# Latent attention on eight cores: two heads' early queries in one tile, sample-query products in one wide chain, inverse denominators spread by transposes

**Trace summary.** The page is one execution under the profiler, slowest core; times in us unless marked ns, Lnnn a source line. Parts: engine busy times, 40 slices in busy tenths (PEclk is TensorE's granted clock), DMA queues, the critical chain, the costliest instruction groups (busy, mean ns, idle before and its releaser), DMA issues.

```text
span 728.2 us, 11300 instructions; the slowest of 8 cores (714.6 to 728.2 us)
## 1 busy us (share of the span) xinstructions
PE 690.1 (95%) x4615; PEld 615.9 (85%) x4615; DVE 416.4 (57%) x667; ACT 312.4 (43%) x511; POOL 228.1 (31%) x195
## 2 busy tenths in 40 slices
PE   5988999999799989999999999998999989999996
PEld 5967776775469979999999999998999978888884
DVE  4675665653562675532334553534556654799983
ACT  5434354655432534333233334331223316897661
POOL 0752222212250597763237753106100022000000
PEclk9999799997699999999999999999999999999999
DMA  8602111143440478777775344309545549999950
GB/s 246 190 1 72 42 51 32 32 181 126 142 175 1 151 241 245 234 214 230 247 227 206 124 166 174 116 1 338 208 165 209 156 147 298 329 344 348 361 215 30
DMA packets 23678, 127.68 MB, mean 175 GB/s; under 512 B 3818, under 2 KB 4979, under 8 KB 11130
## 3 DMA queue, kind: packets, MB, share of 16 engines
q1 hardware_dynamic: 22858, 122.24, 49.6%
q0 software_dynamic: 768, 4.72, 1.9%
HBM read 123.19 MB, written 14.75 MB: 189 GB/s over the span
## 4 chain that ended last, share of the span: by engine, by line
PE 84%; DVE 8%; DMA 3%; ACT 2%; issue 2%; SPq 1%; DVEq 0%; ACTq 0%
PE ps L488 16%; PE ps L489 15%; PE ps L492 15%; PE ps L722 5%; PE ps L1109 4%; PE ps L1145 4%; PE ps L768 3%; PE ps L500 2%; PE ps L736 2%; PE ps L1113 2%; PE ps L1150 2%; PE ps L816 1%; PE ps L704 1%; DMA wraw<-in_w_uv 1%; DMA xT<-in_xT 1%
## 5 line engine op out<-in xcount | busy, mean ns | idle before, releaser
L2217 POOL TENSOR_TENSOR whl<-wraw,whl 128x512 fp32r<-128x512 f32 (+3 forms) x89 | 99.3, 1148 | 119.6 <-ACT whl L1898 119.6
L1898 ACT ACTIVATE whl<-wraw 128x2048 fp32r<-128x2048 f32 (+3 forms) x69 | 75.5, 1136 | 106.9 <-PE ps L492 54.4
L488 PE MATMUL ps<-hA,whl 128*128 128x258 f32 (+1 forms) x328 | 97.2, 297 | 3.4 <-DVE dq L1702 2.7
L489 PE MATMUL ps<-hA,whl 128*128 128x258 f32 (+1 forms) x328 | 96.3, 294 | 0.0
L492 PE MATMUL ps<-hA,whl 128*128 128x258 f32 (+1 forms) x328 | 95.5, 295 | 0.0
L488 PEld LDWEIGHTS ps<-hA,whl 128*128 128x128 f32 x328 | 62.7, 191 | 4.1 <-issue 3.0
L489 PEld LDWEIGHTS ps<-hA,whl 128*128 128x128 f32 x328 | 62.9, 192 | 0.0
L492 PEld LDWEIGHTS ps<-hA,whl 128*128 128x128 f32 x328 | 62.3, 192 | 0.0
L2217 POOL TENSOR_TENSOR whlB<-wraw,whlB 128x512 fp32r<-128x512 f32 x36 | 47.8, 1360 | 43.3 <-ACT whlB L1898 43.3
L1648 DVE TENSOR_TENSOR whl<-wraw,whl 128x2048 fp32r<-128x2048 f32 x20 | 45.8, 2290 | 18.0 <-ACT whl L1898 18.0
L1914 ACT ACTIVATE uT<-tmp 128x322 fp32r<-128x322 f32 x32 | 15.2, 474 | 75.7 <-DVE tmp L1388 75.7
(11 more groups left out here) (353 smaller groups left out, 1786.7 us busy)
## 6 DMA issues: line engine op xcount, KB each, us to landing
wraw<-in_w_up SPq DMA_DIRECT2D x20, 1024.0 KB, 7.2
wraw<-in_w_down SPq DMA_DIRECT2D x20, 1024.0 KB, 5.7
wraw<-in_w_qkv SPq DMA_DIRECT2D x18, 1024.0 KB, 5.3
out_ds<-in_state SPq DMA_DIRECT2D x18, 512.0 KB, 8.0
tail_w<-in_w_up SPq DMA_DIRECT2D x6, 1024.0 KB, 12.7
tail_h<-in_w_up SPq DMA_DIRECT2D x6, 1024.0 KB, 14.4
tail_h<-in_w_down SPq DMA_DIRECT2D x6, 1024.0 KB, 13.6
tail_w<-in_w_down SPq DMA_DIRECT2D x6, 1024.0 KB, 12.5
```

Of the source, the lines that this page charges most:

```text
L488: pe.matmul(ps[:, 2 * u + a, 0:w], hi(k), rhs(k, 0)[:, c], start=first, stop=False)
L489: pe.matmul(ps[:, 2 * u + a, 0:w], hi(k), rhs(k, 1)[:, c], start=False, stop=False)
L1898: ins = act.activation(dst(0), src, ACT.Copy)
L2217: ins = pool.tensor_tensor(dst[..., c], src[..., c], hi[..., c].bitcast(F32), ALU.subtract)
```

**Timings so far.**

| | before |
|---|---|
| median of 3 runs | 728.37 us |
| profiled execution, span of the slowest core | 728.2 us |
| PE busy (TensorE matmul) | 690.1 us, 95% |
| DVE busy (VectorE) | 416.4 us, 57% |
| ACT busy (ScalarE) | 312.4 us, 43% |
| chain that ended last | PE 84%, DVE 8%, DMA 3%, ACT 2% |

**Task.**

```python
q = (rmsnorm(x @ w_dq, g_q) @ w_uq).reshape(B, T, 16, 64 + 32)      # 16 heads
c_kv = rmsnorm((x @ w_dkv)[..., :256], g_kv); k_pe = rope(kv_a[..., 256:])
# prompt
k_nope = einsum("bsc,chn->bshn", c_kv, w_uk); v = einsum("bsc,chv->bshv", c_kv, w_uv)
s = (q_nope . k_nope + q_pe . k_pe) * scale, masked causally
o = softmax(s) @ v
# sample: one query against 4096 cached latents
q_lat = einsum("bthn,chn->bthc", q_nope, w_uk)
s_past = q_lat . ckv_past + q_pe . kpe_past
s_new = q_lat . c_kv + q_pe . k_pe
```

**Patch.** The early tile holds the 64 early queries of both heads on 128 rows, and so has one row reduction, one exponential and two full transposes in place of two, two and four smaller ones; the second matmul of its scores writes rows 64 to 127. Its scores are made one step earlier in the order. The projections write one bank each, in banks 6 and 7 by turns, and the keys of 512 tokens are one group of 512 columns in place of two of 256. The narrow products of the sample queries are replaced by one chain of 8 products of 256 columns in the last pair, over a block layout of the queries; VectorE transposes its result. VectorE writes each inverse denominator out 64 times, and two transposes and one product with a folded identity spread them. The copies of the dilated layer's last query are transposes in place of products.

```diff
+        PER_PAIR = 2 * NT - 1
+        def tile_of(n, a):
+            return PER_PAIR * (n // NT) + (2 * (n % NT) - 1 + a if n % NT else 0)
...
-                u = z_begin() if m < NT else z_begin(3, every=True)
+                if m < NT:
+                    bank = 2 * z_begin()
+                else:
+                    bank = project_bank(m)          # 6 + m % 2
+                    pe.wait_ge(tile_taken, tiles[0] - (0 if m < NT + 2 else 1))
...
-                    for a in range(2):
-                        out = ps[:, 2 * u + a, 0:2 * P]
-                        tok = slice(2 * a * P, 2 * (a + 1) * P)
-                        for k in range(2):
-                            pe.matmul(out, hi[:, k, :], ckvH[:, k, 0, tok], start=(k == 0), stop=False)
...
+                    for k in range(2):
+                        pe.matmul(ps[:, bank, :], hi[:, k, :], ckvH[:, k, 0, 0:NP], start=(k == 0), stop=False)
...
-            def latent_queries(p):
-                pe.wait_ge(wuk_in[p % 2], 16 * (p // 2 + 1))
-                pe.wait_ge(queries_kept, 2 * (p + 1))
-                for k in range(2):
-                    for a in range(2):
-                        h = 2 * p + a
-                        ins = pe.matmul(ps[:, 6 + k, LQ + h:LQ + h + 1], wuk_pair(p)[:, a, k * P:(k + 1) * P],
-                                        qS[0:NOPE, h, :], start=True, stop=True, skip_group_check=True)
+            def latent_queries():
+                pe.wait_ge(wuk_in, 16)
+                pe.wait_ge(queries_kept, H)
+                pe.wait_ge(tile_taken, tiles[0])
+                for p in range(H // 2):
+                    ins = pe.matmul(ps[:, 6, 0:KVL], query_rows[:, p].rearrange("p r h -> p (r h)"), wuk[:, p], start=(p == 0), stop=(p == H // 2 - 1))
...
             def scores(n):
-                if n >= 2:
-                    pe.wait_ge(probs_ready, 2 * (n - 1))
                 for a in range(2):
                     h = 2 * p + a
-                    ins = pe.matmul(ps[0:nq, 2 * (n % 2) + a, 0:(t + 1) * P], qh[...], kh[...], start=True, stop=True)
+                    s_ = tile_of(n, a) if n % NT else tile_of(n, 0)
+                    if s_ >= 4:
+                        pe.wait_ge(probs_ready, s_ - 3)
+                    rows_ = slice(0, P) if n % NT else slice(a * nq, (a + 1) * nq)
+                    ins = pe.matmul(ps[rows_, s_ % 4, 0:(t + 1) * P], qh[...], kh[...], start=True, stop=True, skip_group_check=True)
...
             def turn_first(n):
-                for a in range(2):
-                    for b in range(2):
-                        c = (2 * a + b) * EARLY_Q
-                        ins = pe.transpose(ps[:, 4, c:c + EARLY_Q], pr[0:EARLY_Q, n % 3, a, b * P:(b + 1) * P], ident[0:EARLY_Q, 0:EARLY_Q])
+                for b in range(2):
+                    ins = pe.transpose(ps[:, 4, b * P:(b + 1) * P], pr[:, n % 3, 0, b * P:(b + 1) * P], ident[:])
...
             def spread_den(p):
-                for i, (t, q0, nq) in enumerate(QTILES):
-                    for a in range(2):
-                        ins = pe.matmul(ps[a * VD:(a + 1) * VD, 4, q0:q0 + nq],
-                                        rdens[0:nq, 2 * i + a:2 * i + a + 1].to_broadcast([nq, VD]), ident[0:nq, 0:nq],
-                                        start=True, stop=True, skip_group_check=True)
+                pe.matmul(ps[:, 4, 0:EARLY_Q], rdens[:, 0, :], folded[:], start=True, stop=True, skip_group_check=True)
+                for i in range(1, NT):
+                    q0 = QTILES[i][1]
+                    ins = pe.transpose(ps[:, 4, q0:q0 + P], rdens[:, i, :], ident[:])
...
                 if i == 2 and p:
                     values(p - 1)
+                if i == 2 and n + 1 < NI:
+                    pe.wait_ge(tile_taken, tiles[0])
+                    pe.wait_ge(queries_kept, 2 * (p + 2))
+                    scores(n + 1)
+                if i == 2 and p:
                     spread_den(p - 1)
...
-                if i == 0 and n < NI:
-                    pe.wait_ge(tile_taken, tiles[0])
-                    latent_queries(p)
+                if n == NI - NT:
+                    latent_queries()
...
-                        ins = pe.matmul(ps[:, 2 * u, f * P:(f + 1) * P], dq[:, gi, f, TS - 1:TS].to_broadcast([P, P]), ident[:],
-                                        start=True, stop=True, skip_group_check=True)
+                        ins = pe.transpose(ps[:, 2 * u, f * P:(f + 1) * P], dq[:, gi, f, TS - 1:TS].to_broadcast([P, P]), ident[:])
...
+            dve.memset(query_rows, 0.0)
+            dve.memset(rdens[:], 0.0)
...
-                    dve.tensor_copy(qS[:, h, :], qh[:, h % 4, SMP:SMP + 1]).then_inc(queries_kept, 1)
+                    dve.tensor_copy(query_rows[step * NOPE:(step + 1) * NOPE, j, :, h], qh[0:NOPE, h % 4, SMP:SMP + 1].to_broadcast([NOPE, 4]))
+                    dve.tensor_copy(qS[64:96, h, :], qh[64:96, h % 4, SMP:SMP + 1]).then_inc(queries_kept, 1)
...
-                    dve.reciprocal(rdens[0:EARLY_Q, 0:2], dens[0:EARLY_Q, (p - 1) % 2, 0:2])
-                    dve.reciprocal(rdens[:, 2:], dens[:, (p - 1) % 2, 2:]).then_inc(reciprocal_ready, 1)
+                    for a in range(2):
+                        r = slice(a * EARLY_Q, (a + 1) * EARLY_Q)
+                        dve.reciprocal(rdens[r, 0, a * VD:(a + 1) * VD], dens[r, (p - 1) % 2, 0, :].to_broadcast([EARLY_Q, VD]))
+                    dve.reciprocal(rdens[:, 1:, :].rearrange("p i (a n) -> p (i a) n", a=2),
+                                   dens[:, (p - 1) % 2, 2:, :].to_broadcast([P, 4, VD])).then_inc(reciprocal_ready, 1)
```

More of the change, by code:

```diff
@@ L110, in program @@
         cx.close()
+        cx = ExitStack()
+        wuk_room = sb("wuk_room", [P, DT, 2, T], F32, cx)
+        cx.close()
         hA = sb("hA", [P, DT, 2, T], F32R)
@@ L130, in program @@
         nbs = sb("nbs", [P, 4], F32, cm)
-        dens = sb("dens", [P, 2, 2 * NT], F32, cm)
-        rdens = sb("rdens", [P, 2 * NT], F32, cm)
+        dens = sb("dens", [P, 2, 2 * NT, 1], F32, cm)
+        rdens = sb("rdens", [P, NT, P], F32, cm)
+        folded = sb("folded", [P, EARLY_Q], F32, cm)
         ckvT = sb("ckvT", [P, 2, T], F32, cm)
@@ L231, in program @@
         x1 = xT[:, :, REST + FIRST_OWN:REST + FIRST_OWN + TS]
-        wuk_pair = lambda p: sq[0:NOPE, p % 2, 0:2 * KVL].rearrange("p (a c) -> p a c", a=2)
+        wuk = wuk_room[:, :, :, TQ:TQ + P]
+        query_rows = sq[:].rearrange("p a n -> p (a n)")[:, 0:H // 2 * P].rearrange("p (j r h) -> p j r h", j=H // 2, r=4)
         wuv = KT_room[:, 2, 0:2 * H * VD].rearrange("p (k m) -> p k m", k=2)
-        qrep = sq[:].rearrange("p a n -> p (a n)")[:, 0:8 * H].rearrange("p (j h) -> p j h", j=8)
+        q_lat = rstd[:, REST:REST + KVL]
+        q_blocks = q_lat.rearrange("p (j h) -> p j h", j=8)
         prod = rstd[:, 0:3 * H].rearrange("p (k n) -> p k n", k=3)
@@ L304, in program @@
              "chunk_low_v", "latents_stored", "rows_stored", "states_copied", "own_normed", "heads_turned", "hidden_ready", "wide_used"))
-        wuk_in = [semaphore(f"wuk_in{i}") for i in range(2)]
+        wuk_in = semaphore("wuk_in")
         gather_in = [semaphore(f"gather_in{i}") for i in range(NG)]
@@ L322, in program, with heads_in @@
         TURN = {item: i for i, item in enumerate(turn_order())}
+        PER_PAIR = 2 * NT - 1
+        def tile_of(n, a):
+            return PER_PAIR * (n // NT) + (2 * (n % NT) - 1 + a if n % NT else 0)
+        def heads_in(n):
+            return range(2) if n % NT else range(1)
         def turned_at(n, a):
@@ L431, in program @@
         AHEAD = NT + 1
+        project_bank = lambda m: 6 + m % 2
         first_col = lambda gi: NEAR if gi == 0 else CLASS
@@ L682, in project @@
                     c = slice(step * P, (step + 1) * P)
-                    ins = whole(u, lambda k: hi[:, k, c], lambda k: lo[:, k, c], lambda k, hl: cqH[:, k, hl, :], range(3), QUERIES)
+                    for k in range(3):
+                        pe.matmul(ps[:, bank, 0:TQ], hi[:, k, c], cqH[:, k, 0, :], start=(k == 0), stop=False)
+                        pe.matmul(ps[:, bank, 0:TQ], hi[:, k, c], cqH[:, k, 1, :], start=False, stop=False)
+                        ins = pe.matmul(ps[:, bank, 0:TQ], lo[:, k, c], cqH[:, k, 0, :], start=False, stop=(k == 2))
                 else:
                     hi, lo = wparts(slot_[0], 3 * MC, 2, P)
-                    for a in range(2):
-                        out = ps[:, 2 * u + a, 0:2 * P]
-                        tok = slice(2 * a * P, 2 * (a + 1) * P)
-                        for k in range(2):
-                            pe.matmul(out, hi[:, k, :], ckvH[:, k, 0, tok], start=(k == 0), stop=False)
-                            pe.matmul(out, hi[:, k, :], ckvH[:, k, 1, tok], start=False, stop=False)
-                            ins = pe.matmul(out, lo[:, k, :], ckvH[:, k, 0, tok], start=False, stop=(k == 1))
+                    for k in range(2):
```

(113 more changed lines are left out.)

15 lines of the change are left out of this document (4 added, 11 removed).

**After the run.** Faster: a run takes 1.3% less time than it did.

The changed kernel takes 720.99 us (median of 5 executions, from 719.83 us), the kernel before 728.46 us (median of 5). The medians differ by 7.5 us. The ratio of the executions that are compared is 0.9874, with a 95% interval of 0.9844 to 0.9904: between 7 and 11 us faster. The cores of one execution differ as well: in the profiled execution of the kernel before they took from 714.6 us, at a mean granted clock of 0.987, to 728.2 us, at 0.971. Executions in which the cores of one die ran at a lower granted clock than the others, as one of the five here at 737.0 us, are left out of every comparison.

What follows compares the result with a forecast made beforehand. TensorE was taken to bound the attention's pairs. Savings of 15.4, 1.0 and 1.5 us, less 4.0 and 1.0 us, gave 13 us, less 1 us for new waits: 716.5 us, range 709 to 724.

Steps and rivals of the forecast that it cites:

- narrow products: In each pair of heads, eight records of narrow sample-query products leave TensorE's list, saving 1.0 us.
- early scores: In each pair, the two heads' early scores, 1.08 us, should overlap on different halves of the array, saving 0.45 us.
- spreading: In each pair, spreading the denominators takes 0.84 us and twelve records; four records remain, saving 0.5 us.
- What leaves TensorE's list comes off the time until another engine takes over: In the attention's pairs, 14.3 us each back to back, work removed from always-busy TensorE shortens the time directly.
- The saving of a pair: In each attention pair, the shorter products, scores, spreading, turns and key projections together save 2.2 us.
- The wider turns and key projections: In each pair, turns and key projections made wider give perhaps 0.25 us together.
- Over seven pairs 15.4 us: Across the attention, the 2.2 us saving of a pair counts seven times, 15.4 us; the last pair adds only 1 us.
- VectorE's clearing before the first pair costs about 1 us: At the start of the attention, TensorE waits while VectorE clears buffers, a loss of about 1 us.
- Less 1 us for new waits: Over the whole change, an allowance of 1 us taken off the summed 13 us gain for new waits.
- The wide products: Eight products of 256 float32 columns come back as a cost, about 0.5 us each, 4.0 us in all.
- The dilated layer's transposes: In the dilated layer, transposes halve 24 records of 3.2 us, saving 1.5 us.
- The way to the other side: Wide reciprocals and earlier scores make TensorE wait in every pair, clock falls toward 0.61, kernel about 732 us; slower: chance 0.05.

**Why the prediction was right in its direction and too large in its size.**

**The main cause.** The kernel is faster because TensorE's work in each of the attention's pairs of heads became shorter: a pair takes 12.76 us in place of 14.29, and from the first sum of values to the last it is 86.3 us on the median core in place of 96.6. The narrow sample-query products (0.98 us a pair) are the largest part. With four such products put back into each pair of the changed kernel, a pair took 13.67 us and that stretch 90.4 us; the one time measured, 725.8 us against 721.0, points the same way but was taken beside slower executions. The early scores (1.01 to 0.58 us) and the spreading of the inverse denominators (0.84 to 0.42 us) are most of the rest. The spreading's share is half eaten up: with the narrow reciprocals and the old products put back, a pair grew by only 0.20 us. The early scores' two halves were not undone alone.

**The forecast was 716.5 us, with a range of 709 to 724; the kernel takes 720.99.** It is faster, inside the range, by 7.5 us in place of 12.

**"What leaves TensorE's list comes off the time until another engine takes over", read from TensorE being busy in every microsecond.** True of the changed kernel, not of the old one. With three of four narrow products left out of the old kernel, 0.67 us left the list and only 0.18 us the pair (14.29 to 14.11), because the scores of the next tile then waited for ScalarE to free their banks. With that wait made per head, the pair fell to 13.62 us. The change waits tile by tile and has one early exponential where there were two, and none of its pairs shows that wait; which of these two frees it was not tried apart.

**The saving of a pair, forecast 2.2 us, measured 1.53 us.** The terms themselves were nearly right: early scores 0.43 us (forecast 0.45), spreading 0.42 us (0.5), narrow products 0.98 us (1.0). The wider turns and key projections, 0.25 us by the forecast, gave 0.37 us from start to start: 0.21 us in the turns behind the early scores, 0.14 us in the query projections, and only 0.02 us in the key projections, which are six matmuls of 512 columns in place of twelve of 256 (1.50 to 1.48 us). What was missed is a new wait. The early scores used to stand behind the early turns and covered ScalarE's copy of them; the change moves them forward, and TensorE waits 0.56 us in each pair. Another 0.11 us is lost ahead of the early scores, which now wait for VectorE's copy of the keys. With the early scores put back in their old place the wait was gone, a pair took 12.07 us and the kernel 714.4 us, so a pair could have saved the forecast 2.2 us. The two heads' early scores now write different halves of the rows and overlap. The Trainium skill, "TensorE: Matmul & The Clock Gate", Part 3: Packing small matmuls — row/col tiling, says that small matmuls whose outputs lie in different column groups run at the same time; the trace agrees, with 0.58 us for 1.01.

**"Over seven pairs 15.4 us."** The forecast multiplied its saving by seven. In the traces a pair has its steady length five times between the first and the last sum of values: on cores at full clock these five fell from 71.4 to 64.1 us. The two shorter intervals behind them fell from 21.1 to 20.5 us together, with the wide products in them, and the stretch ahead of the first sum of values grew from 29.4 to 30.1 us on the median core.

**"VectorE's clearing before the first pair costs about 1 us."** It costs more. The clears and the folded identity take 1.74 us on VectorE ahead of the first query copies, and TensorE waits about 3.54 us in place of 1.98 for the first keys. With the clears moved ahead, into VectorE's idle time, the wait was 2.21 us and the stretch up to the first sum of values 3.7 us shorter (30.1 to 26.4 us); the clock stayed up there on five cores of eight, and in the changed kernel on none. How much of this is the clears' own doing is open: in the kernel before, with the short wait, the clock fell there on six cores. With the clears moved the later stretches were 1.9 us longer, so the whole attention gained 1.6 us on the median core, and the 716.1 us of that kernel are not explained by the clears alone.

**"Less 1 us for new waits."** The written-out reciprocals were seen as a load on VectorE in the middle of the attention, where they cost about 0.2 us a pair. Their larger price is at its end, where nothing overlaps them: 2.86 us in place of 0.23 us between the last exponentials and the turning of the gathered keys, with TensorE idle for 3.6 to 5.0 us in place of 1.3 to 2.0. The lower clock there is in both kernels. With narrow reciprocals and twelve records of spreading put back, the time from the first sum of values to the last sample score was 101.7 us against 103.4, although the pairs were 0.20 us longer; the kernel took 718.3 us, which by itself does not tell the two apart. As a whole that part of the change does not pay.

**The wide products, forecast 4.0 us, take 3.6 us** (16 records; 3.5 us from their start to the next one's). **The dilated layer's transposes, forecast to save 1.5 us,** save 0.46 us at each of three places (at one of them 0.81 us for eight records became 0.35 us for four), 1.4 us in all. From the end of the attention to the end of the kernel the median core saves only 0.4 us; where the other microsecond went is open.

**The way to the other side** had TensorE wait for VectorE in every pair, with the clock falling in the attention. Gaps did open, but the larger one, 0.56 us a pair, is a wait for ScalarE, and VectorE's share is some 0.2 us; in the changed kernel the granted clock stays at 1.00 on every core from 90 to 165 us.

**What to carry to other kernels.**

An engine without a gap is not yet the limit: look at how much slack the next dependency has (here 0.2 us) before counting what leaves the list, and make the waits as fine as the buffers that they guard. Work between a producer and the copy that it triggers hides that copy, so moving it opens a gap of the copy's length. Wide arithmetic on a second engine cost 0.2 us a pair in the middle of this stage, and nearly its whole length, 2.6 us, at the end, where nothing covered it; set-up belongs where its engine idles. Count how often a saving recurs at full length: here five times between the first and the last sum, and not seven.

**What the runs showed of the hardware that was not expected.**

A reciprocal on VectorE costs by its columns, and far more than the masked reductions on the same engine: 0.55 us for 64 columns and 1.75 us for 256, so (1.75 - 0.55) / 192 = 6.2 ns a column, while the masked reductions go from 384 columns in 0.57 us to 512 in 0.70 us, 1.0 ns a column. The Trainium skill, "VectorE: DVE Perf Modes", First, the fixed hardware budget, says that the reciprocal divides iteratively with a repeat count of 8. As an estimate that would be eight times a plain pass; the rows show about six, and the measurement decides.

Float32 products with both heads in the same 64 columns of the array took 1.01 us, and in different halves 0.58 us. In projections the matmuls of 256 columns start 0.12 us apart and those of 512 columns 0.23 us, so halving their number gives next to nothing.

How the clock answers to a wait differs from core to core. The ten microseconds from 70 to 80 us, at the start of the attention, had, behind a wait of 3.5 us (the changed kernel), a granted clock of 0.51 to 0.83 of full speed on the eight cores; behind 2.2 us (clears moved ahead) 1.00 on five and 0.66 to 0.83 on three; behind 2.0 us (the kernel before) 1.00 on two, 0.83 or 0.84 on five and 0.54 on one, which was the slowest core of its execution. Even behind the shorter wait the clock fell on most cores. That the length of the wait makes the difference is not shown: each is one execution, and the window does not lie over the same work on every core.
